# A two-layer encoder on one core: ends of the FFN loops, order of a gated product, index products between two projections, and the final scaling

## The chip, the cores and the metric

The kernel runs on one core of a Trainium2 chip. The metric is device time in microseconds (us), from one launch to its end. Three executions of the kernel before took 2988.56, 2989.19 and 2990.41 us; the median is 2989.19 us.

## The reference

Two layers run over 1024 prompt tokens, 16 meta tokens and 8 sample streams of 16 tokens (1168 tokens together; the kernel pads them to 1170 columns). Layer 0 is a grouped attention over a sliding window; layer 1 lets a light indexer score all keys, and each query attends to its best ones. Each layer ends with a gated FFN whose gate goes through a short causal convolution. A last RMS norm gives the output. All is float32.

```python
def rms_norm(x, g):
    y = x * lax.rsqrt(jnp.mean(x * x, axis=-1, keepdims=True) + EPS)
    return y * g
...
raw = jnp.einsum('bqhe,ble->bqhl', qi, ki) * IDX_DIM ** -0.5          # layer 1, the indexer
score = jnp.einsum('bqhl,bqh->bql', jax.nn.relu(raw), wi) * N_IDX_HEADS ** -0.5
_, idx = lax.top_k(score, topk)
...
def conv_ffn(x, left, g, w_gate, w_up, cw, cb, w_down):
    xn = rms_norm(x, g)
    a = xn @ w_gate
    ap = jnp.concatenate([left, a], axis=1)
    ac = cb + sum(ap[:, j:j + L] * cw[j] for j in range(CONV_W))
    y = (jax.nn.gelu(ac) * (xn @ w_up)) @ w_down
    return y, ap[:, -(CONV_W - 1):]
...
for i in range(DEPTH):
    # attention of layer i, h = h + o @ wo, then
    h = h + conv_ffn(h, ...)
return rms_norm(h, g_final), caches
```

## The kernel before

**Tiling.** Activations stay transposed on the chip: `h` is 128 partitions x 8 slabs x 1170 columns, and the 1170 columns are three chunks of 390 (`NCH`, `CH`). Each float32 operand is split into a high and a low part (`XH` and `XL`, the names xh and xl in the trace), and a product is w_hi times x_hi, w_hi times x_lo and w_lo times x_hi. One product of a 128-column weight tile is thus 8 slabs x 3 x 3 = 72 matmuls. `h` itself is added to bank by bank (`residual`), its squares are gathered in `acc` by VectorE and GpSimd, and the RMS scale is multiplied in later, when a product leaves PSUM (`R`, rms_scale).

**Order.** Every engine has a program of its own, written out by hand, and semaphores join them. SyncE loads weight chunks, GpSimd splits them into w_hi and w_lo, TensorE (PE) multiplies. Products alternate between two sets of PSUM banks, `ps[0]` and `ps[1]`; the semaphore `evac` (printed as gemm_out) says that a set is read out. Two further banks `tb[0]` and `tb[1]` (ps_tr in the trace) take transpositions, and `far`, `near` and `po` serve the attention.

**The gated product.** The first product after each norm is `gemm` with `gate`: for each of the 8 slabs it waits for the low part `xl` of that slab and then issues nine matmuls (L1381). Behind it stands `square_sum` (L1396), then the next product. In front of it ScalarE writes `xh` (L1942) and VectorE `xl` (L2089) and half of the additions to `acc` (L2097).

**The FFN.** 22 tiles of 128 hidden units per layer. A loop iteration makes two tiles: gate product and up product of each (`job`, L1417), with the `down` product of the previous two tiles between (L1433), whose eight outputs are added to `h` on VectorE (L665). For the up product VectorE multiplies the bank by the RMS scale (L740), then by the activated gate `ac` (L744, L747), ScalarE makes the high part `gu_hi`, and VectorE the low part `gu_lo` (L749). After the loop stand 22 transpositions of the convolution context (`ctx_transposes`, L1453, in six groups of up to four, copied out by ScalarE and VectorE in turn), and then the last `down`.

**The index products.** The indexer's scores are 40 chunks of two (head, half) pairs (`index_chunk`, L1697): ScalarE takes the relu, VectorE weighs and adds (L2277, L2280). Ten chunks stand between the matmuls of the projection product `J_MIX`, ten in `J_MIX + 1`, twenty behind, mixed with the eight sample streams (`stream_behind`, L1732, L1733, L1739). `take_qi` (L2254, L2256) reads out the queries that a projection product gave; the chunks of that product's heads need it.

**The end.** After the last `down`: the sum of squares by nine products of one column (L1873), a square root on ScalarE, a reciprocal on VectorE, then 18 groups of four transpositions (L1881, two groups for each of nine row tiles), each scaled by VectorE with the row's RMS scale and the gain (L2487), and a store of 512 KB for each row tile (L1151).

## Time and profile before

| | before |
|---|---|
| median of 3 executions | 2989.19 us |
| the profiled execution, its own time | 2989.44 us |
| its span, first to last instruction | 2987.7 us |
| PE busy | 2881.6 us, 96 % of the span |
| VectorE (DVE) busy | 1521.5 us, 51 % |
| GpSimd (POOL) busy | 902.0 us, 30 % |
| ScalarE (ACT) busy | 676.0 us, 23 % |
| mean granted clock of PE | 0.983 |

Times in the trace are counted from the start of the span. A row names the engine, the line of the kernel, the operation, output and inputs, how many instructions it groups, and in brackets how long the engine stood idle before and what ended that. The granted clock is given as a share of full speed: 1.00 is 2.4 GHz, 0.50 is 1.2 GHz.

### The profile page before, as it was taken

The numbers are of one execution on the slowest core, as the hardware profiler recorded it, in microseconds if no ns is written. First come the engines' busy times: TensorE is split into PE (matmuls) and PEld (weight loads), VectorE is DVE, ScalarE is ACT, GpSimd is POOL, SyncE is SP. The second block draws the span as 40 slices with busy tenths as digits, with TensorE's granted clock in tenths as the row PEclk, the third lists the DMA queues.
The fourth block names the chain that finished last, engine by engine and source line by source line (L and its number), as shares of the span: only waits on it lengthen the run. The fifth ranks groups of instructions, "written<-read, shape, count | busy, mean of one in ns | idle before, by whom it ended". The sixth has DMA issues, their size and how long they took to land. (4 is left out here: it accounts for less than half of the span.)

```text
span 2987.7 us, 47694 instructions
## 1 busy us (share of the span) xinstructions
PE 2881.6 (96%) x18405; PEld 2707.4 (91%) x18405; DVE 1521.5 (51%) x2719; ACT 676.0 (23%) x1324; POOL 902.0 (30%) x861
## 2 busy tenths in 40 slices
PE   7999999999999999999888999999999999999997
PEld 6987798999999999988588777789999999999996
DVE  5046615544444444445588777532644444444445
ACT  3035511000000000013466655532100000000002
POOL 4233333222222222224123754323222222222221
PEclk8999999999999999999999999999999999999998
DMA  4430011111111111114012000021111111111111
GB/s 122 65 96 10 21 29 36 37 37 40 42 42 42 42 42 42 42 35 129 1 35 72 10 11 9 20 79 36 36 43 42 42 36 41 42 42 42 35 35 73
DMA packets 178196, 129.66 MB, mean 43 GB/s; under 512 B 25313, under 2 KB 168353, under 8 KB 177846
## 3 DMA queue, kind: packets, MB, share of 16 engines
q1 hardware_dynamic: 178066, 127.90, 14.9%
q8 instruction: 85, 1.39, 0.2%
q14 instruction: 45, 0.37, 0.0%
HBM read 111.13 MB, written 15.16 MB: 42 GB/s over the span
## 5 line engine op out<-in xcount | busy, mean ns | idle before, releaser
L665 DVE TENSOR_TENSOR h<-h,ps_gemm 128x1170 f32<-128x1170 f32 x192 | 263.7, 1373 | 407.8 <-PE ps_gemm L1433 232.4
L1195 POOL CAST w_hi<-w_raw 128x1024 fp32r<-128x1024 f32 x120 | 125.1, 1042 | 1130.2 <-PE ps_gemm L1417 624.9
L1417 PE MATMUL ps_gemm<-xh,w_hi 128*128 128x390 f32 x1920 | 448.1, 341 | 0.0
L1417 PE MATMUL ps_gemm<-xh,w_lo 128*128 128x390 f32 x1920 | 448.1, 342 | 0.0
L1417 PE MATMUL ps_gemm<-xl,w_hi 128*128 128x390 f32 x1920 | 446.1, 340 | 0.0
L1417 PEld LDWEIGHTS ps_gemm<-xh,w_hi 128*128 128x128 f32 x1920 | 352.5, 189 | 0.0
L1417 PEld LDWEIGHTS ps_gemm<-xl,w_hi 128*128 128x128 f32 x1920 | 349.4, 189 | 0.0
L1417 PEld LDWEIGHTS ps_gemm<-xh,w_lo 128*128 128x128 f32 x1920 | 349.1, 189 | 0.0
L1198 POOL TENSOR_TENSOR w_lo<-w_raw,w_hi 128x1024 fp32r<-128x1024 f32 x120 | 288.1, 2401 | 17.4
L1381 PE MATMUL ps_gemm<-xl,w_hi 128*128 128x390 f32 (+1 forms) x1152 | 272.5, 345 | 0.0
L1433 PE MATMUL ps_gemm<-gu_lo,w_hi 128*128 128x390 f32 x1056 | 248.7, 344 | 0.0
L1433 PE MATMUL ps_gemm<-gu_hi,w_hi 128*128 128x390 f32 x1056 | 247.6, 343 | 0.9 <-DVE h L665 0.9
L1433 PE MATMUL ps_gemm<-gu_hi,w_lo 128*128 128x390 f32 x1056 | 245.8, 341 | 0.0
L740 DVE TENSOR_TENSOR gb<-ps_gemm,rms_scale 128x1170 f32<-128x1170 f32 x44 | 60.6, 1377 | 338.5 <-PE ps_gemm L1417 327.3
L1942 ACT ACTIVATE gu_hi<-gb 128x1170 fp32r<-128x1170 f32 x44 | 52.0, 1182 | 798.0 <-DVE gb L747 798.0
L673 ACT ACTIVATE ac<-ac 128x1184 f32<-128x1184 f32 x44 | 52.6, 1195 | 728.2 <-DVE ac L727 728.2
L1381 PEld LDWEIGHTS ps_gemm<-xl,w_hi 128*128 128x128 f32 (+1 forms) x1152 | 213.6, 192 | 0.8
L1381 PE MATMUL ps_gemm<-xh,w_hi 128*128 128x390 f32 (+1 forms) x768 | 187.7, 354 | 26.6 <-DVE xl L2089 21.6
L1433 PEld LDWEIGHTS ps_gemm<-gu_lo,w_hi 128*128 128x128 f32 x1056 | 194.3, 190 | 0.0
L1433 PEld LDWEIGHTS ps_gemm<-gu_hi,w_hi 128*128 128x128 f32 x1056 | 192.5, 190 | 1.8 <-issue 1.7
L1433 PEld LDWEIGHTS ps_gemm<-gu_hi,w_lo 128*128 128x128 f32 x1056 | 193.4, 190 | 0.0
L1381 PE MATMUL ps_gemm<-xh,w_lo 128*128 128x390 f32 (+1 forms) x768 | 185.3, 350 | 0.0
(393 smaller groups left out, 4346.5 us busy)
## 6 DMA issues: line engine op xcount, KB each, us to landing
w_raw<-in_w_gate SPq DMA_DIRECT2D x44, 512.0 KB, 3.8
w_raw<-in_w_up SPq DMA_DIRECT2D x44, 512.0 KB, 3.8
w_raw<-in_w_down SPq DMA_DIRECT2D x44, 512.0 KB, 3.3
w_raw<-in_w_in_b SPq DMA_DIRECT2D x13, 512.0 KB, 4.1
w_raw<-in_w_qkv_a SPq DMA_DIRECT2D x10, 512.0 KB, 4.0
residual_park<-h SPq DMA_DIRECT2D x1, 4680.0 KB, 13.7
h<-residual_park SPq DMA_DIRECT2D x8, 585.0 KB, 8.2
out<-yt SPq DMA_DIRECT2D x9, 512.0 KB
```

Source lines behind the costliest of these rows:

```text
L665: dve.tensor_tensor(c3(h[:, m, :]), c3(h[:, m, :]), pse(j), ALU.add).then_inc(evac[j % 2], 1)
L673: act.activation(ac[:, 0:GA - 2], ac[:, 0:GA - 2], ACT.Gelu_apprx_tanh).then_inc(gel_done, 1)
L740: dve.tensor_tensor(c3(gb[:]), pse(j), c3(R[:]), ALU.mult).then_inc(evac[j % 2], 1)
L1195: pool.tensor_copy(whi[c % 3][:], raw[c % 2][:]).then_inc(w_hi_done, 1)
L1198: pool.tensor_tensor(wlo[c % 3][:], raw[c % 2][:], whi[c % 3][:].bitcast(F32), ALU.subtract).then_inc(w_split, 1)
L1381: mm = pe.matmul(ps[j % 2][0:n, m, 0:CH], w[:, k, 0:n], x[:, k, m * CH:(m + 1) * CH], start=(k == 0 and w is wh and x is x_hi), stop=(k == ...
L1417: mm = pe.matmul(ps[j % 2][:, m_, 0:CH], w[:, k, :], x[:, k, m_ * CH:(m_ + 1) * CH], start=(k == 0 and w is wh and x is XH), stop=(k == KT ...
L1433: mm = pe.matmul(ps[(j + m_) % 2][:, i_, 0:CH], w[:, m_, :], x[:, u, i_ * CH:(i_ + 1) * CH], start=(u == 0 and w is wh and x is guh), stop ...
L1942: return act.activation(dst, src, ACT.Copy, scale=scale)
```

## The change

1. `gemm` with `gate` issues the 48 matmuls that need only `xh` first (they wait for `xh` slab by slab), and then the 24 matmuls of `xl`. Around norms 1 and 3 VectorE's last addition to `acc` moves from ahead of the eight `xl` to behind the third.
2. `up` multiplies `ac` by the RMS scale ahead of the product's end, and then has one set of three operations (780, 260 and 128 columns) from PSUM to `gb`.
3. The last iteration of the FFN loop is written out. Of the 22 transpositions, eight stand behind its `down`, eight behind its first up product, six behind the last up product; VectorE alone copies them. The last down product (`last_down`) makes the first tile's half of two outputs before it waits for the second tile.
4. The index chunks are divided 10, 20, 10, and one stream stands behind each of chunks 32 to 39. `take_qi` stands three additions earlier on VectorE.
5. At the end, the 18 groups of transpositions go through the first half of the features for all nine row tiles and then through the second half; three groups stand ahead of the sum of squares. That sum takes `acc` and the last squares as two operands, 18 products, in place of GpSimd's last addition. First halves are multiplied by the gain alone and scaled later by ScalarE, in place.

```diff
         def ffn_act(act, copy, l, j0):
...
-                wait_at(act, prod_done, F + 1, 2, i)
+                wait_at(act, evac[ju % 2], ju // 2 + 1, 6, i)
...
             def up(F, u, j, i):
...
-                dve.tensor_tensor(c3(gb[:]), pse(j), c3(R[:]), ALU.mult).then_inc(evac[j % 2], 1)
...
-                dve.tensor_tensor(gb[:, 0:MAIN], gb[:, 0:MAIN], ac[:, 0:MAIN], ALU.mult)
...
+                wait_at(dve, gel_done, F + 1, 2, i)
+                dve.tensor_tensor(ac[:, 0:MAIN], ac[:, 0:MAIN], R[:, 0:MAIN], ALU.mult)
+                dve.tensor_tensor(acs, acs, Rs, ALU.mult).then_inc(ac_scaled, 1)
...
+                wait_at(dve, mm_done, j + 1, 12, i)
+                dve.tensor_tensor(gb[:, 0:2 * CH].rearrange("p (c n) -> p c n", c=2), src[:, 0:2, 0:CH],
+                                  ac[:, 0:2 * CH].rearrange("p (c n) -> p c n", c=2), ALU.mult)
+                dve.tensor_tensor(gb[:, 2 * CH:MAIN], src[:, 2, 0:MAIN - 2 * CH], ac[:, 2 * CH:MAIN], ALU.mult)
...
+            pair(F0 + FT - 2, jb + 12 * (FT // 2 - 2), None, take_ctx)
...
+        MIXED = 3 * MIX
...
-            b = (m - half_c - 4) // 2
-            return b if m >= half_c + 4 and m % 2 == half_c % 2 and b < DEC_BATCH else None
+            b = m - MIXED - 2
+            return b if 0 <= b < DEC_BATCH else None
...
+                g = G_FIN + 9 + tt
+                sp.wait_ge(tr_out[g % 2], g // 2 + 1)
+                sp.wait_ge(fin_scaled, tt + 1)
...
-            add_squares(4)
+            for k in (1, 3, 5):
+                add_one(4, k)
...
+                if gate is not None:
+                    for k in range(KT):
+                        pe.wait_ge(xh_done, gate + k + 1)
+                        for w in (wh, wl):
...
+                    for k in range(KT):
+                        pe.wait_ge(xl_done, gate + k + 1)
+                        for m in range(NCH):
+                            mm = pe.matmul(ps[j % 2][0:n, m, 0:CH], wh[:, k, 0:n], x_lo[:, k, m * CH:(m + 1) * CH],
...
+                ctx_transposes(m // 2, g_ctx, 0)
+                job(c + 3, jl + 9, 0, 0)
+                ctx_transposes(m // 2, g_ctx, 2)
+                job(c + 4, jl + 10, 0, 0)
+                job(c + 5, jl + 11, 0, 0)
+                ctx_transposes(m // 2, g_ctx, 4)
+                last_down(c + 6, jl + 12, gu0 + FT)
+
+            def last_down(c, j, f_done):
...
+                pe.wait_ge(gul_done, f_done - 1)
+                for m_ in range(2):
+                    pe.wait_ge(evac[(j + m_) % 2], (j + m_) // 2)
+                    products(m_, 0)
+                pe.wait_ge(w_split, c + 2)
+                pe.wait_ge(gul_done, f_done)
+                for m_ in range(KT):
+                    if m_ >= 2:
+                        pe.wait_ge(evac[(j + m_) % 2], (j + m_) // 2)
+                        products(m_, 0)
+                    products(m_, 1).then_inc(mm_done, 1)
...
-                m0 = MIX * (j - J_MIX)
+                m0, m1 = ((0, MIX), (MIX, MIXED))[j - J_MIX]
...
-            pe.wait_ge(acc_done, 7 * 5)
...
+            for gi in range(3):
+                turn_final(gi)
+            pe.wait_ge(acc_done, 7 * 4 + 6)
+            pe.wait_ge(sq_done, 8 * 5)
...
+                pe.matmul(far[0][:, tt:tt + 1], x4["acc"][:, c], mean_w[:, 0:1], start=True, stop=False)
+                mm = pe.matmul(far[0][:, tt:tt + 1], x4["sq0"][:, c], mean_w[:, 0:1], start=False, stop=True)
...
+                copy(y, y, rs_f[:, tt:tt + 1]).then_inc(fin_scaled, 1)
...
                 if m in (1, 3):
...
                         low_part(m, k)
+                        if k == 2:
+                            add_square(m, KT - 2)
...
+            for i, (n0, n1) in enumerate(((0, half // 2), (half // 2, 3 * half // 2))):
+                for n in range(n0, n1 - 3):
                     add_scores(n)
                 take_qi(2 + i)
+                for n in range(n1 - 3, n1):
+                    add_scores(n)
...
+                kk, tt = divmod(gi, 9)
...
+                if kk == 0:
+                    dve.tensor_tensor(y, tb[g % 2][:], gain, ALU.mult).then_inc(tr_out[g % 2], 1)
+                else:
+                    dve.scalar_tensor_tensor(y, tb[g % 2][:], rs_f[:, tt:tt + 1], gain, ALU.mult, ALU.mult).then_inc(tr_out[g % 2], 1)
```

PE at the end of layer 1's FFN, before: the end of the last up product (xh, w_lo), the transpositions of the convolution context, and the last down product (gu_hi, gu_lo), whose first matmul waits for the low part of both hidden tiles (hidden_lo_done).

```order
L1417 MATMUL ps_gemm<-xh,w_lo 128x390 x3
...
L1453 MATMUL ps_tr<-ident,conv_ctx 18x128 [waits tr_out_act,conv_step]
L1453 MATMUL ps_tr<-ident,conv_ctx 18x128 x3
...
L1453 MATMUL ps_tr<-ident,conv_ctx 18x128 [waits tr_out_dve]
L1453 MATMUL ps_tr<-ident,conv_ctx 18x128
L1433 MATMUL ps_gemm<-gu_hi,w_hi 128x390 [waits w_split,hidden_lo_done,gemm_out0]
L1433 MATMUL ps_gemm<-gu_hi,w_hi 128x390 x2
L1433 MATMUL ps_gemm<-gu_lo,w_hi 128x390 x3
L1433 MATMUL ps_gemm<-gu_hi,w_lo 128x390 x3
```

The same place in the change.

```order
L1450 MATMUL ps_gemm<-xh,w_lo 128x390 x3
L1518 MATMUL ps_tr<-ident,conv_ctx 18x128 [waits tr_out_act,conv_step]
L1518 MATMUL ps_tr<-ident,conv_ctx 18x128 x3
L1518 MATMUL ps_tr<-ident,conv_ctx 18x128 [waits tr_out_dve]
L1518 MATMUL ps_tr<-ident,conv_ctx 18x128
L1496 MATMUL ps_gemm<-gu_hi,w_hi 128x390 [waits gemm_out0,hidden_lo_done,w_split]
...
L1496 MATMUL ps_gemm<-gu_hi,w_hi 128x390 [waits gemm_out1]
...
L1496 MATMUL ps_gemm<-gu_hi,w_hi 128x390 [waits hidden_lo_done,w_split]
L1496 MATMUL ps_gemm<-gu_hi,w_hi 128x390 x2
L1496 MATMUL ps_gemm<-gu_lo,w_hi 128x390 x3
L1496 MATMUL ps_gemm<-gu_hi,w_lo 128x390 x3
```

Six transpositions are left there, and 18 matmuls of the first hidden tile, nine for each of two outputs, stand ahead of the wait for the second.

PE in the projection product J_MIX + 1, before (kit, qi is an index chunk's half; between two chunks stand nine matmuls of the product).

```order
L1697 MATMUL ps_tr<-kit,qi 128x384 [waits index_relu_done,gemm_out1]
L1697 MATMUL ps_tr<-kit,qi 128x384
L1381 MATMUL ps_gemm<-xh,w_lo 128x390 x3
L1381 MATMUL ps_gemm<-xh,w_hi 128x390 x3
L1381 MATMUL ps_gemm<-xl,w_hi 128x390 x3
L1697 MATMUL ps_gemm<-kit,qi 128x512 [waits index_relu_done]
L1697 MATMUL ps_gemm<-kit,qi 128x512
L1381 MATMUL ps_gemm<-xh,w_lo 128x390 x3
```

The same place in the change.

```order
L1762 MATMUL ps_tr<-kit,qi 128x384 [waits index_relu_done,gemm_out1]
L1762 MATMUL ps_tr<-kit,qi 128x384
L1762 MATMUL ps_gemm<-kit,qi 128x512 [waits index_relu_done]
L1762 MATMUL ps_gemm<-kit,qi 128x512
L1414 MATMUL ps_gemm<-xh,w_lo 128x390 x3
L1414 MATMUL ps_gemm<-xh,w_hi 128x390 x3
L1414 MATMUL ps_gemm<-xl,w_hi 128x390 x3
L1762 MATMUL ps_tr<-kit,qi 128x320 [waits index_relu_done]
L1762 MATMUL ps_tr<-kit,qi 128x320
L1762 MATMUL ps_gemm<-kit,qi 128x320 [waits index_relu_done]
L1762 MATMUL ps_gemm<-kit,qi 128x320
```

Two or three chunks now stand between nine matmuls and the next nine, where one or two stood.

VectorE at the end of the program, before (ctx_rows are the copies of the convolution context, yt the output rows).

```order
L781 COPY ctx_rows<-ps_tr 18x512 [waits pe_transposed] x2
L781 COPY ctx_rows<-ps_tr 18x256 [waits pe_transposed]
...
L665 TENSOR_TENSOR h<-h,ps_gemm 128x1170 [waits gemm_done] x2
L2097 TENSOR_TENSOR acc<-acc,sq 128x1170 [waits squares_added,square_done]
L2480 RECIPROCAL final_scale<-final_scale 128x9 [waits final_roots_out]
L2487 SCALAR_TENSOR_TENSOR yt<-ps_tr,final_scale,gfin 128x512 [waits pe_transposed,final_gain_in,rms_scale_done]
L2487 SCALAR_TENSOR_TENSOR yt<-ps_tr,final_scale,gfin 128x512 [waits pe_transposed] x17
```

The same place in the change.

```order
L666 TENSOR_TENSOR h<-h,ps_gemm 128x1170 [waits gemm_done] x2
L2174 TENSOR_TENSOR acc<-acc,sq 128x1170 [waits squares_added,square_done]
L2572 TENSOR_TENSOR yt<-ps_tr,gfin 128x512 [waits pe_transposed,final_gain_in]
L2572 TENSOR_TENSOR yt<-ps_tr,gfin 128x512 [waits pe_transposed] x2
L2567 RECIPROCAL final_scale<-final_scale 128x9 [waits final_roots_out]
L2572 TENSOR_TENSOR yt<-ps_tr,gfin 128x512 [waits pe_transposed,rms_scale_done]
L2572 TENSOR_TENSOR yt<-ps_tr,gfin 128x512 [waits pe_transposed] x5
L2574 SCALAR_TENSOR_TENSOR yt<-ps_tr,final_scale,gfin 128x512 [waits pe_transposed] x9
```

Nine row halves without the row's scale now stand ahead of the nine that have it; the first store needs the first of these nine, where before it needed the second row half of 18.

## Rows read from the trace of the kernel before

**Rows 1.** The page's first part: busy time and share of each engine.

```profile
PE 2881.6 (96%) x18405; PEld 2707.4 (91%) x18405; DVE 1521.5 (51%) x2719; ACT 676.0 (23%) x1324; POOL 902.0 (30%) x861
```

**Rows 2.** PE's waits: waiting line, releaser, us in total, times, longest.

```profile
PE ps_gemm L1381 <- DVE xl L2089: 21.6, 9, 6.3
...
PE ps_tr L1453 <- DVE ctx_rows L781: 6.7, 2, 6.2
```

**Rows 3.** Timeline, FFN end, layer 0: start, duration, instruction [idle before, releaser].

```profile
1323.91 1.03 PE L1453 MATMUL ps_tr<-ident,conv_ctx 128*18 128x128 f32 x8
1324.18 1.38 DVE L740 TENSOR_TENSOR gb<-ps_gemm,rms_scale 128x1170 f32<-128x1170 f32 x1 [4.89 <-PE ps_gemm L1417]
...
1327.80 1.18 ACT L1942 ACTIVATE gu_hi<-gb 128x1170 fp32r<-128x1170 f32 x1 [7.23 <-DVE gb L747]
...
1329.08 1.38 DVE L749 TENSOR_TENSOR gu_lo<-gb,gu_hi 128x1170 fp32r<-128x1170 f32 x1 [1.43 <-ACT gu_hi L1942]
...
1331.10 3.25 PE L1453 MATMUL ps_tr<-ident,conv_ctx 128*18 128x128 f32 x14 [6.16 <-DVE ctx_rows L781]
...
1338.88 1.37 DVE L665 TENSOR_TENSOR h<-h,ps_gemm 128x1170 f32<-128x1170 f32 x1 [4.24 <-PE ps_gemm L1433]
...
1342.11 1.37 DVE L665 TENSOR_TENSOR h<-h,ps_gemm 128x1170 f32<-128x1170 f32 x1 [1.85 <-PE ps_gemm L1433]
```

**Rows 4.** Timeline, FFN end of layer 1.

```profile
2923.56 1.03 PE L1453 MATMUL ps_tr<-ident,conv_ctx 128*18 128x128 f32 x8
...
2936.88 1.37 DVE L665 TENSOR_TENSOR h<-h,ps_gemm 128x1170 f32<-128x1170 f32 x1 [3.70 <-PE ps_gemm L1433]
```

**Rows 5.** Timeline, a gate's read-out: first and last of its three operations.

```profile
1311.29 0.97 DVE L705 TENSOR_TENSOR ga<-ps_gemm,rms_scale 128x780 f32<-128x780 f32 x1 [5.08 <-PE ps_gemm L1417]
...
1312.51 0.28 DVE L708 TENSOR_TENSOR ga<-ps_gemm,rms_scale 128x128 f32<-128x128 f32 x1
```

**Rows 6.** Timeline, norm 1 and its gated product.

```profile
487.69 1.38 DVE L665 TENSOR_TENSOR h<-h,ps_gemm 128x1170 f32<-128x1170 f32 x1 [11.49 <-PE ps_gemm L1381]
...
492.41 13.28 DVE L2089 SCALAR_TENSOR_TENSOR xl<-h,gains,xh 128x1170 fp32r<-128x1170 f32 x8
...
493.98 1.31 PE L1381 MATMUL ps_gemm<-xh,w_hi 128*128 128x390 f32 x3 [6.33 <-DVE xl L2089]
...
509.05 2.42 PE L1396 MATMUL ps_tr<-acc,mean_weights 128*128 128x390 f32 x6
```

**Rows 7.** Timeline, index products.

```profile
1435.68 1.35 PE L1697 MATMUL ps_tr<-kit,qi 64*128 64x384 f32 x4 [2.42 <-DVE qi L2256]
...
1457.61 1.02 PE L1697 MATMUL ps_gemm<-kit,qi 64*128 64x512 f32 x4
...
1459.44 3.26 DVE L2280 SCALAR_TENSOR_TENSOR scm<-rl,kitok,scm 128x1024 f32<-128x1024 f32 x2 [1.48 <-ACT rl L2017]
...
1464.28 6.63 PE L1697 MATMUL ps_far<-kit,qi 64*128 64x384 f32 x20 [4.92 <-issue]
...
1489.09 1.88 PE L1697 MATMUL ps_far<-kit,qi 64*128 64x448 f32 x8
```

**Rows 8.** Timeline, the last residual and what follows.

```profile
2959.45 1.38 DVE L665 TENSOR_TENSOR h<-h,ps_gemm 128x1170 f32<-128x1170 f32 x1 [1.85 <-PE ps_gemm L1433]
...
2965.05 3.97 PE L1873 MATMUL ps_far<-mean_weights,acc 128*128 128x1 f32 x18 [5.64 <-POOL acc L1178]
...
2971.71 12.69 SPq L1151 DMA_DIRECT2D out<-yt  x9
2972.08 11.91 DVE L2487 SCALAR_TENSOR_TENSOR yt<-ps_tr,final_scale,gfin 128x512 f32<-128x512 f32 x16 [0.46 <-PE ps_tr L1881]
```

**Rows 9.** The page's DMA issues: count, KB each, median us to landing.

```profile
residual_park<-h SPq DMA_DIRECT2D x1, 4680.0 KB, 13.7
```

**Rows 10.** Windows: us, engines' busy us, granted clock, DMA share, GB/s.

```profile
2965.00:2969.00 4.00, 3.95 (x19) 3.98 (x20) 0.00 (x0) 0.00 (x0) 0.00 (x0) 0.50 0.00 0
...
2979.00:2980.00 1.00, 1.00 (x8) 0.72 (x8) 0.91 (x2) 0.00 (x0) 0.00 (x0) 1.00 1.03 426
```

More of the change, by code:

```diff
@@ L680, in ffn_act @@
             for u in range(2):
-                tile(F0 + u, u, None, j0)
-            with act.Fori(0, FT // 2 - 1) as i:
+                tile(F0 + u, u, None, j0 + 1 + 2 * u, j0)
+            with act.Fori(0, FT // 2 - 2) as i:
                 for u in range(2):
-                    tile(F0 + 2 + u, u, i, j0 + 4 + 9)
+                    tile(F0 + 2 + u, u, i, j0 + 4 + 9 + 2 * u, j0 + 4 + 9)
+            jb = j0 + 4 + 12 * (FT // 2 - 2)
+            for u in range(2):
+                tile(F0 + FT - 2 + u, u, None, jb + 9 + 2 * u, jb + 9)
         def ffn_dve(dve, l, j0):
@@ L1443, in ffn, with products, ctx_transposes @@
                     job(c0 + 9, jb + 11, i, 0)
-                it = FT // 2 - 1
-                ctx_transposes(m // 2, g_ctx)
-                down(c0 + 4 + 6 * it, jb + 12 * it, 0, gu0 + FT)
-            def ctx_transposes(l, g0):
-                pe.wait_ge(conv_step, 3 * FT * (l + 1))
-                for gi in range(6):
+                it = FT // 2 - 2
+                c, jl = c0 + 4 + 6 * it, jb + 12 * it
+                job(c, jl, 0, 0)
+                down(c + 1, jl + 1, 0, gu0 + FT - 2)
+                ctx_transposes(m // 2, g_ctx, 0)
[6 more added lines that the diff above has]
+            def last_down(c, j, f_done):
+                def products(m_, u):
+                    wh, wl = whi[(c + u) % 3], wlo[(c + u) % 3]
+                    guh, gul = x3["gu_hi"], x3["gu_lo"]
+                    for w, x in ((wh, guh), (wh, gul), (wl, guh)):
+                        for i_ in range(NCH):
+                            mm = pe.matmul(ps[(j + m_) % 2][:, i_, 0:CH], w[:, m_, :], x[:, u, i_ * CH:(i_ + 1) * CH],
+                                           start=(u == 0 and w is wh and x is guh), stop=(u == 1 and w is wl))
+                    return mm
+                pe.wait_ge(w_split, c + 1)
+                pe.wait_ge(gul_done, f_done - 1)
[9 more added lines that the diff above has]
+                    products(m_, 1).then_inc(mm_done, 1)
+            def ctx_transposes(l, g0, gi0):
+                pe.wait_ge(conv_step, 3 * FT * l + 3 * min(4 * gi0 + 8, FT))
+                for gi in (gi0, gi0 + 1):
                     tr_free(g0 + gi)
@@ L1742, in _ @@
             pe.wait_ge(tos_scaled, 1)
-            for m in range(half_c, NIXC):
+            for m in range(MIXED, NIXC):
                 index_chunk(m)
@@ L1869, in _, with turn_final @@
                 pe.wait_ge(evac[par], (J_FIN - par + 1) // 2)
-            pe.wait_ge(acc_done, 7 * 5)
-            for tt in range(9):
-                c = cols(tt) if tt < 8 else slice(MAIN, MAIN + SAMPLE)
-                mm = pe.matmul(far[0][:, tt:tt + 1], x4["acc"][:, c], mean_w[:, 0:1], start=True, stop=True)
-            mm.then_inc(mm_done, 1)
-            for gi in range(18):
+            def turn_final(gi):
                 g = G_FIN + gi
-                tt, kk = divmod(gi, 2)
+                kk, tt = divmod(gi, 9)
                 c = cols(tt) if tt < 8 else slice(MAIN, MAIN + SAMPLE)
```

105 lines of the change are left out of this document (59 added, 46 removed).

## Prediction

> **What bounds the kernel now.** The page's first part comes first: PE is busy for 2881.6 us of the span, 96 % [rows 1]. A change that leaves PE's work as it is can win only where PE stands still or runs at its low clock. The list of PE's waits says where: it waits 21.6 us for the low parts ahead of a gated product and 6.7 us for copies of the convolution context [rows 2]. The timeline around each edit then shows the path that ends each gap. The profiled execution took 2989.44 us, 0.25 us above the median of 2989.19; the sum below is made against 2989.44. Two measured times of this kernel can be told apart from about 0.2 % on, 6 us.
>
> **FFN ends.** In layer 0 the last up product ends at 1323.91, where the first transpositions start, and the first residual after it starts at 1338.88, 15.0 us later [rows 3]. In between PE stands still for 6.16 us and then issues 14 transpositions in 3.25 us, where eight had taken 1.03: the clock has fallen. The hidden tile's path in the same rows is long: gu_hi starts 3.9 us after the product's end.
>
> In the change 16 of the transpositions stand in earlier places, where PE has products to do on either side. At 1.03/8 = 0.13 us each they put the last product's end off by 2.1 us, to 1326.0. From there VectorE starts after 0.27 us (1324.18 − 1323.91). Its three-operation set from PSUM is priced by a gate's read-out, which has the same shape: from 1311.29 to 1312.79, 1.5 us [rows 5]. About 0.15 to ScalarE, 1.18 for gu_hi, 0.10, and 1.38 for gu_lo [rows 3] make 4.6, with 0.1 to PE 4.7 us. PE meanwhile has six transpositions (0.8) and the first tile's half of two outputs. A whole output takes 3.23 us (1342.11 − 1338.88), so a half takes 1.61 and the two 3.2: PE waits 0.7 us. Another 1.61 finishes the first output. The first residual starts at 6.4 us, 1332.4 in place of 1338.88: −6.5. The second output is one half later, not one whole: −1.6. The rest follows at the pace of before, so **−8.0** for layer 0.
>
> In layer 1 the product's end is 2923.56 and the first residual 2936.88 [rows 4]. The change gives 2923.56 + 2.1 + 6.4 = 2932.1, −4.8, and again −1.6: **−6.4**. The ends of this term: if PE's 0.7 us wait or slow copies bring a low clock for the first products, each end loses 1.5 us; if the wait is nil, each wins 0.7. The price of the copies, six now on VectorE, is nothing while PE has products to do; without that cover it would be a wait like the 6.16 us.
>
> `up` itself, 44 times, adds nothing inside the loop: VectorE multiplies ac while PE is still in the up product, the bank comes free after 1.5 us where one operation took 1.38 [rows 3, 5], and the next product on that bank comes a whole product later. If this cover were gone (ac late by more than a product), each tile would lose time; VectorE, busy for 51 % of the span [rows 1], is far from that.
>
> **Index products.** Chunks change places, and PE's work is the same, so the gain is in four pauses. (a) The first chunk in product J_MIX + 1 waits 2.42 us for the queries [rows 7]; take_qi three additions earlier removes it: −2.4. (b) After the product PE waits 4.92 us, which holds two additions of 3.26 us and then the read-out of the queries; with the read-out ahead of the additions some 1.8 us are left: −3.1. (c) The first five chunks behind the product (x20 is five of four matmuls) took 6.63 us, 1.33 each, and at full clock two take 1.88, 0.94 each [rows 7]: with a shorter pause the clock need not fall, −1.9. (d) The same after the first pause, an estimate from (c) for one chunk and its nine matmuls: −0.6. The sum is **−8.0**. Against it, where three chunks stand in a row the third waits for the first one's relu, at most 0.5 us four times; and the clock may fall in the 1.8 us pause all the same. The ends are −4 and −9.5. Nothing covers the stage behind: it starts when the last scores are there.
>
> **Gated product, norms 1 and 3.** The last residual starts at 487.69, VectorE's eight xl run from 492.41 to 505.69, PE stands still for 6.33 us and starts at 493.98, and the product ends at 509.05 [rows 6]. Norm 3 looks the same; the nine waits of 21.6 us [rows 2] hold both, with the product 0.7 us further behind its last xl there. In the change the 48 matmuls of xh fill the gap (an output of down is 18 matmuls in 3.23 us, 0.18 each, so 8.6 us), but the product still ends after the last xl, and VectorE's work up to it is the same: xl8 at 505.7, then three matmuls, 0.6 us, 506.3 in place of 509.05. That is −2.7 with a full clock, −3.4 in norm 3, −6 for both. But from 496 to 506 PE has only 0.54 us of work for each xl, one per 1.4 us or more, and before, the clock fell around such gaps: the first three matmuls at 493.98 took 1.31 us, where three at 0.18 are 0.54. With a low clock at the product's end the sum of squares (2.42 us) and the first matmuls behind it go slowly: up to 2.4 us more, and about 2 for the next product, so a loss of up to 0.8 each. I take **−2** for both, nearer to the slow case, since that row at 493.98 comes from the same place; ends −6 and +1.5. Norm 0 and norm 2 count nothing: in norm 2 PE has no such wait, in norm 0 the xl come one by one behind the input either way.
>
> **Final scaling.** D is the last residual's start, 2959.45 before. The span ends 28.3 us later. Before: GpSimd's addition ends the 5.64 us wait at D + 5.6, the sums take 3.97, nine scalings of 1.5 us each follow, and the stores go out as rows come ready, the last at 2984.4 [rows 8]. In the change GpSimd's addition is gone. The transpositions of three groups stand first; VectorE gives the third only after its last addition to acc and one scaling (D + 3.5), so the sums start at about D + 4.4. They are twice as many: 7.9 us at the low clock of before (0.50 [rows 10]), 4 at the full one. So the root and the reciprocal are there at D + 9.5 to D + 13.2 (before: D + 10.1). Then seven groups (11.91/16 = 0.74 us each) pass before the first row is whole: first store at D + 14.9 to D + 18.6, before at 2971.71, D + 12.3. From there rows come every 0.74 us, but a store of 512 KB takes 1.23 us at the 426 GB/s of a full window [rows 10], so nine of them queue: 11.1 us and an estimated 2.4 for issue and landing, 13.5. One transfer of 4680 KB, about as much, took 13.7 [rows 9]. The end is D + 28.4 to D + 32.3: 0 to +4. Since the clock was low here before, I take **+3.7**.
>
> A rule bears on this: the Trainium skill, page DMA: Bandwidth & Descriptors, section Specifications, gives some 358 GB/s as the limit between HBM and one core; by it the nine stores (4.72 MB) would take 13.2 us, an estimate, and the sum would be 2.1 us higher. The window at 426 GB/s, stores only, speaks against it here.
>
> **Sum.** −8.0 − 6.4 − 8.0 − 2.0 + 3.7 = −20.7: 2989.4 − 20.7 = 2968.7 us.
>
> **Rivals.**
> Full clock: in norms 1 and 3 and at the end the clock stays up, so these give −6 and 0, and the sum is −8.0 − 6.4 − 8.0 − 6.0 + 0 = −28.4, 2961.0. For it: PE pauses less than before in both places. Against: the single columns of the sums did not raise the clock over 4 us [rows 10]. Chance 0.2.
> Index without gain: the longer rows of chunks wait for ScalarE's relu and the far stage starts slow, so only (a) stays and is partly given back; −1 in place of −8, and norms lose 1.5: 2979. Chance 0.1.
> Slower: the chunks go at the pace of ScalarE and VectorE, not of PE. The last two chunks before took from 1457.61 to 1462.70 until they were added, 5.1 us [rows 7], 2.5 us per chunk. If each of the 20 chunks in J_MIX + 1 took that and not 0.94, the product would end 32 us later, and the kernel would take 3000. The point from which it is slower than before is 0.94 + 20.7/20 = 2.0 us a chunk. For it: two banks alternate, and a chunk waits for the relu of the one two ahead. Against: additions of two chunks take 3.26 us at the widest, 1.6 each, less than nine matmuls and 2.5 chunks give per chunk (1.6), and relus are shorter still. Chance 0.03.
> The change does not do what it says at the end: no crowding, each store as fast as its row, and the end gains 3 us: 2962. Chance 0.07, next to the first rival.
>
> **How the numbers follow.** The forecast, 2968.7 (its own range 2964 to 2974), has 0.6. Of the rest, 0.27 lies at 2961 to 2962, 0.1 at 2979, 0.03 at 3000. The range 2960 to 2977 leaves out the last two and a little below. Faster by over 0.2 % (below 2983.2): 0.93. Within: 0.04, between 2983 and 2995, from the index rival with more lost. Slower (above 2995.2): 0.03.
>
> **What would show it.** The first residual of the last down comes 6.4 us after the last up product's end in both layers, with a PE wait under 1 us. The wait of 2.42 us ahead of the first chunk is gone, and the pause before the far chunks is about 1.8 us. The 6.33 us waits ahead of the gated products are replaced by many short ones, and the product ends 0.6 us (full clock) or 1 us (half) after the last xl. At the end the first store goes out 15 to 19 us after the last residual, and nine stores end 13.5 us later. I am wrong if PE waits for relus inside J_MIX + 1, or if a clock at 0.50 lasts long behind one of the new seams.

## The result

The changed kernel took 2970.48 us (median of four executions, 2970.41 to 2972.05) against 2989.8 (2988.56 to 2991.28, four executions): a ratio of 0.9936, interval 0.9919 to 0.9954, some 19 us less. The profiled execution took 2970.41 us, its span is 2968.6. The forecast was 2968.7 with a range of 2960 to 2977. The sum was near, but two of its terms were not: the index products gave 2.3 us where 8 were forecast, and the gated products gave 3.9 where 2 were.

The table cuts both profiled executions at the same landmarks. A stage's length leaves out where the stage starts, and that matters here: the last residual of norm 1 started between 486.7 and 497.5 us in the profiled executions of the change and of the runs below, with the code up to that point the same in all of them but the one with the old gated product (487.0). So a few microseconds of a whole time say nothing about an edit; the stages say more.

| stage | before | after | difference | forecast |
|---|---|---|---|---|
| start to norm 1's last residual | 487.69 | 486.68 | −1.0 | 0 |
| norm 1: last residual to the product after the sum of squares | 23.32 | 21.64 | −1.7 | −1 |
| layer 0's FFN, to the next sum of squares | 865.05 | 857.37 | −7.7 | −8.0 |
| the product behind that sum of squares to the one behind the scores (index stage) | 119.13 | 116.80 | −2.3 | −8.0 |
| attention of layer 1, to norm 3's last residual | 589.52 | 588.43 | −1.1 | 0 |
| norm 3, as norm 1 | 23.99 | 21.81 | −2.2 | −1 |
| layer 1's FFN, to the last residual | 848.79 | 842.23 | −6.6 | −6.4 |
| last residual to the span's end | 28.25 | 31.69 | +3.4 | +3.7 |

PE's busy time on the page is much as in [rows 1], of a span that is 19.1 us shorter:

```profile
PE 2883.8 (97%) x18423; PEld 2706.7 (91%) x18423; DVE 1532.7 (52%) x2815; ACT 679.5 (23%) x1327; POOL 916.9 (31%) x860
```

So the gain lies in PE's waits. In the list of them (line, releaser, total, times, longest) the waits for `xl` went from 21.6 us [rows 2] to 6.2, and those for the context's copies are gone; waits for `xh` (the 7.4 us lie in norm 0) and for relus (`rl`) are new.

```profile
PE ps_gemm L1402 <- ACT xh L2015: 7.4, 6, 2.6
PE ps_gemm L1407 <- DVE xl L2166: 6.2, 3, 3.0
...
PE ps_far L1762 <- ACT rl L2089: 2.9, 2, 1.7
PE ps_far L1762 <- issue: 1.7, 1, 1.7
...
PE ps_gemm L1762 <- ACT rl L2089: 1.6, 3, 1.2
...
PE ps_gemm L1496 <- DVE gu_lo L757: 1.1, 2, 0.6
```

**FFN ends.** Timeline of the changed kernel at the end of layer 0's FFN (start, duration, instruction, idle before and its releaser):

```profile
1322.97 0.82 PE L1518 MATMUL ps_tr<-ident,conv_ctx 128*18 128x128 f32 x6
...
1323.27 0.97 DVE L751 TENSOR_TENSOR gb<-ps_gemm,ac 128x780 f32<-128x780 f32 x1 [2.50 <-PE ps_gemm L1450]
...
1324.49 0.28 DVE L754 TENSOR_TENSOR gb<-ps_gemm,ac 128x128 f32<-128x128 f32 x1
1324.80 1.19 ACT L2015 ACTIVATE gu_hi<-gb 128x1170 fp32r<-128x1170 f32 x1 [5.52 <-DVE gb L754]
1326.02 1.38 DVE L757 TENSOR_TENSOR gu_lo<-gb,gu_hi 128x1170 fp32r<-128x1170 f32 x1 [1.25 <-ACT gu_hi L2015]
...
1327.55 0.78 PE L1496 MATMUL ps_gemm<-gu_hi,w_hi 128*128 128x390 f32 x3 [0.56 <-DVE gu_lo L757]
1329.45 1.38 DVE L666 TENSOR_TENSOR h<-h,ps_gemm 128x1170 f32<-128x1170 f32 x1 [1.13 <-PE ps_gemm L1496]
...
1331.05 1.37 DVE L666 TENSOR_TENSOR h<-h,ps_gemm 128x1170 f32<-128x1170 f32 x1 [0.23 <-PE ps_gemm L1496]
```

The first residual starts 6.48 us after the last up product's end, where it was 15.0 [rows 3]; the second follows after 1.60. PE stands still for 0.56 us, not 6.16.

**Norms.** The same view around norm 1:

```profile
486.48 0.69 PE L1402 MATMUL ps_gemm<-xh,w_hi 128*128 128x390 f32 x3
486.68 1.37 DVE L666 TENSOR_TENSOR h<-h,ps_gemm 128x1170 f32<-128x1170 f32 x1 [11.49 <-PE ps_gemm L1414]
...
495.45 9.23 DVE L2166 SCALAR_TENSOR_TENSOR xl<-h,gains,xh 128x1170 fp32r<-128x1170 f32 x5
...
500.69 5.39 PE L1407 MATMUL ps_gemm<-xl,w_hi 128*128 128x390 f32 x12 [2.96 <-DVE xl L2166]
505.87 2.91 PE L1429 MATMUL ps_tr<-acc,mean_weights 128*128 128x390 f32 x6
...
508.32 1.01 PE L1414 MATMUL ps_gemm<-xh,w_hi 128*128 128x390 f32 x3
```

PE goes from the last residual's product straight into the products of `xh`. The last `xl` is done at 504.68 (495.45 + 9.23) and the product ends 1.2 us behind it, where it was 3.4 behind [rows 6]. That last `xl` ends 18.0 us after the last residual in both kernels, so moving VectorE's addition shortened nothing; the gain is the product's end. PE's one long wait, of 2.96 us, is for the fifth `xl`: that took 3.83 us beside GpSimd's own addition to `acc`, where the three behind it took 1.43 each. The windows show what the rest costs: after that wait PE runs at half clock up to the sum of squares. (Columns: window, busy time of PE, weight load, VectorE, ScalarE and GpSimd, granted clock, DMA share, GB/s.)

```profile
498.00:500.00 2.00, 0.00 (x0) 0.00 (x0) 2.00 (x1) 0.00 (x0) 1.40 (x1) 1.00 0.00 0
500.00:502.00 2.00, 1.31 (x3) 0.82 (x3) 2.00 (x3) 0.00 (x0) 0.00 (x0) 0.51 0.00 0
...
504.00:506.00 2.00, 2.00 (x7) 1.48 (x6) 0.68 (x1) 0.00 (x0) 0.00 (x0) 0.50 0.00 0
506.00:508.00 2.00, 1.98 (x6) 0.88 (x5) 0.16 (x1) 0.71 (x2) 1.71 (x2) 0.79 0.00 0
508.00:510.00 2.00, 2.00 (x10) 1.73 (x11) 2.00 (x1) 1.62 (x3) 1.71 (x1) 1.00 0.00 0
```

**Index stage.** The reads of the queries come early, as the change says, and the first chunk doesn't wait for them. But ScalarE and PE now wait behind them:

```profile
1421.20 1.37 DVE L2336 TENSOR_TENSOR qi<-ps_gemm,rms_scale 128x1170 f32<-128x1170 f32 x1
...
1422.49 3.03 DVE L2360 SCALAR_TENSOR_TENSOR scm<-rl,kitok,scm 128x896 f32<-128x896 f32 x1
...
1427.67 0.60 ACT L2089 ACTIVATE rl<-ps_gemm 128x512 f32<-128x512 f32 x1 [0.79 <-DVE scm L2360]
...
1428.32 0.81 PE L1762 MATMUL ps_gemm<-kit,qi 64*128 64x320 f32 x4 [1.18 <-ACT rl L2089]
...
1457.19 10.18 DVE L2360 SCALAR_TENSOR_TENSOR scm<-rl,kitok,scm 128x896 f32<-128x896 f32 x9
1457.38 1.77 PE L1762 MATMUL ps_far<-kit,qi 64*128 64x384 f32 x8 [1.72 <-issue]
...
1460.85 0.81 PE L1762 MATMUL ps_far<-kit,qi 64*128 64x320 f32 x4 [1.70 <-ACT rl L2089]
```

ScalarE's relus go to four buffers (`rl`); a relu waits until VectorE has added what the buffer held. Three additions are left behind each read-out, one of them 3.03 us long, and VectorE then has a queue of nine (1457.19, 10.18 us). The pause ahead of the far chunks is 1.72 us, as forecast, but two waits of 1.70 and 1.22 us follow it, and then the clock falls.

PE's waits in the whole stage sum to 10.45 us, where they were 12.43 before; the rest of the 2.3 us, 0.4, is the clock. The two pauses that the change aimed at gave 5.6 us (2.42 to none, 4.92 to 1.72), and the pause behind the last scores shrank by 1.55 (3.15 to 1.60). Against that stand the three waits for relus (1.18, 1.70 and 1.22, 4.1 together) and some 1.1 us in short waits of 0.2 to 0.3 where chunks stand in a row.

**The end.** The first store is issued 18.7 us after the last residual (2936.91), and the nine go out one behind the other:

```profile
2938.38 1.06 PE L1942 MATMUL ps_tr<-ident,h 128*128 128x128 f32 x8 [1.51 <-issue]
...
2954.86 6.75 DVE L2574 SCALAR_TENSOR_TENSOR yt<-ps_tr,final_scale,gfin 128x512 f32<-128x512 f32 x9
...
2955.63 8.85 SPq L1171 DMA_DIRECT2D out<-yt  x9
```

The windows show the sums at half clock and then full transfers:

```profile
2942.00:2944.00 2.00, 2.00 (x11) 2.00 (x11) 0.00 (x0) 0.00 (x0) 0.00 (x0) 0.50 0.00 0
...
2958.00:2960.00 2.00, 1.81 (x12) 1.26 (x12) 1.91 (x3) 0.00 (x0) 0.00 (x0) 1.00 1.03 422
```

From the first store to the span's end it is 13.0 us, against the 13.5 of the working.

### The profile page after: what moved, and what is told of

It reads as the page before. It is cut to its first block and busy times, and to the rows that moved or that the text cites. A ratio compares the mean times of both kernels' runs of the same rounds, so it can differ in the third digit from the quotient of the medians.

```text
span 2968.6 us, 47619 instructions
## 1 busy us (share of the span) xinstructions
PE 2883.8 (97%) x18423; PEld 2706.7 (91%) x18423; DVE 1532.7 (52%) x2815; ACT 679.5 (23%) x1327; POOL 916.9 (31%) x860
## 5 line engine op out<-in xcount | busy, mean ns | idle before, releaser
L1215 POOL CAST w_hi<-w_raw 128x1024 fp32r<-128x1024 f32 x120 | 145.1, 1209 | 1111.8 <-PE ps_gemm L1450 606.9
L1450 PE MATMUL ps_gemm<-xh,w_hi 128*128 128x390 f32 x1920 | 448.5, 341 | 0.0
L1450 PE MATMUL ps_gemm<-xl,w_hi 128*128 128x390 f32 x1920 | 446.1, 340 | 0.0
L1450 PEld LDWEIGHTS ps_gemm<-xl,w_hi 128*128 128x128 f32 x1920 | 349.4, 189 | 0.0
L1414 PE MATMUL ps_gemm<-xl,w_hi 128*128 128x390 f32 x1056 | 246.5, 342 | 0.0
L1466 PE MATMUL ps_gemm<-gu_lo,w_hi 128*128 128x390 f32 x960 | 225.4, 343 | 0.0
L1466 PE MATMUL ps_gemm<-gu_hi,w_hi 128*128 128x390 f32 x960 | 223.9, 341 | 0.0
L1466 PE MATMUL ps_gemm<-gu_hi,w_lo 128*128 128x390 f32 x960 | 223.1, 340 | 0.0
L709 DVE TENSOR_TENSOR ga<-ps_gemm,rms_scale 128x780 f32<-128x780 f32 x44 | 42.7, 971 | 325.0 <-PE ps_gemm L1450 317.1
L1414 PEld LDWEIGHTS ps_gemm<-xl,w_hi 128*128 128x128 f32 x1056 | 193.3, 189 | 0.0
L1466 PEld LDWEIGHTS ps_gemm<-gu_lo,w_hi 128*128 128x128 f32 x960 | 175.9, 189 | 0.0
L1184 POOL CAST w_hi<-w_raw 128x1024 fp32r<-128x1024 f32 (+1 forms) x52 | 53.6, 1031 | 362.7 <-PE ps_gemm L1414 261.3
L1414 PE MATMUL ps_gemm<-xh,w_hi 128*128 128x390 f32 x672 | 159.7, 346 | 3.1 <-issue 1.6
## 6 DMA issues: line engine op xcount, KB each, us to landing
residual_park<-h SPq DMA_DIRECT2D x1, 4680.0 KB, 13.6
```

The costliest lines, as they stand in the source:

```text
L709: dve.tensor_tensor(ga[:, 2:2 + 2 * CH].rearrange("p (c n) -> p c n", c=2), src[:, 0:2, 0:CH], R[:, 0:2 * CH].rearrange("p (c n) -> p c n" ...
L1184: pool.tensor_copy(whi[c % 3][:, :, 0:n], raw[c % 2][:, :, 0:n]).then_inc(w_hi_done, 1)
L1215: pool.tensor_copy(whi[c % 3][:], raw[c % 2][:]).then_inc(w_hi_done, 1)
L1414: mm = pe.matmul(ps[j % 2][0:n, m, 0:CH], w[:, k, 0:n], x[:, k, m * CH:(m + 1) * CH], start=(k == 0 and w is wh and x is x_hi), stop=(k == ...
L1450: mm = pe.matmul(ps[j % 2][:, m_, 0:CH], w[:, k, :], x[:, k, m_ * CH:(m_ + 1) * CH], start=(k == 0 and w is wh and x is XH), stop=(k == KT ...
L1466: mm = pe.matmul(ps[(j + m_) % 2][:, i_, 0:CH], w[:, m_, :], x[:, u, i_ * CH:(i_ + 1) * CH], start=(u == 0 and w is wh and x is guh), stop ...
```

## The experiments

Each starts from the changed kernel.

**Index part undone** (idx_old).

```diff
-        MIXED = 3 * MIX
+        MIXED = 2 * MIX
...
-            for i, (n0, n1) in enumerate(((0, half // 2), (half // 2, 3 * half // 2))):
-                for n in range(n0, n1 - 3):
+            for i in range(2):
+                for n in range(half // 2 * i, half // 2 * (i + 1)):
                     add_scores(n)
                 take_qi(2 + i)
-                for n in range(n1 - 3, n1):
-                    add_scores(n)
...
```

> The changed kernel with the index products and the read-out of the queries divided and placed as before (10, 10, 20 chunks), everything else as in the change. By landmarks the stage from the first matmul of product J_MIX + 1 to the next product takes 62.9 us in the changed kernel and 65.2 before, so theory A (this part of the change is worth 2.3 us, not 8) expects 65 to 66 us for the stage and 2972 to 2974 us in all. Rival B (the part is worth the forecast 8 us, and the shortfall comes from where the stage starts) expects about 70 us for the stage and 2978.

Measured: 2971.53 us (2970.98 to 2971.95). From the product behind norm 2 to the one behind the scores it took 118.72 us, where the kernel before took 119.13 and the change 116.80. By the expectation's landmarks it is 64.8 us, a little under the 65 to 66 of theory A and far from rival B's 70, and PE's waits in the stage are 12.41 us, against 12.43 before. Theory A holds: this part is worth about 2 us.

**Queries read out later** (qi_late, qi_two, qi_one: none, two or one of the group's additions left behind the read-out, where the change leaves three).

```diff
-                for n in range(n0, n1 - 3):
+                for n in range(n0, n1 - 1):
                     add_scores(n)
                 take_qi(2 + i)
-                for n in range(n1 - 3, n1):
+                for n in range(n1 - 1, n1):
                     add_scores(n)
```

> The changed kernel with its 10, 20, 10 chunks, but the queries read out behind all additions of their group, as before. Theory A: the three additions behind an early read-out come late, ScalarE's four relu buffers are full, and PE waits for relus; so with the late read-out the waits of 1.2, 1.7 and 1.2 us for relus go, the pauses of 2.4 and 4.9 us ahead of the first chunk and of the far chunks come back, and the stage takes 62 to 65 us, 2970 to 2973 in all. Rival B: the relu waits come from two or three chunks in a row and stay, the pauses come back on top: 68 us or more for the stage, 2976.

> The changed kernel with the queries read out one addition ahead of the group's end, not three. Theory A: only one addition comes late, so the waits for relus shrink by more than the pauses grow (each by 1.3 to 2.6 us): the stage takes 59 to 62 us, 2967 to 2970 in all. Rival B (chunks in a row are the cause): pauses grow and the relu waits stay, 65 us for the stage, 2973.

> The changed kernel with the queries read out two additions ahead of the group's end. From the first product behind norm 2's sum of squares to the first one behind the scores it took 118.0 us with no addition behind the read-out, 112.8 with one, 116.8 (114 to 117 over four runs) with three. Theory A (pause ahead of the chunks against late additions) expects an optimum between one and two: 111.5 to 114 us. Rival B (any PE wait for relus at the far chunks drops the clock) expects 115 to 117.

Measured, whole times and the index stage:

| additions behind the read-out | time, us | index stage, us | PE's waits in it, us |
|---|---|---|---|
| 0 (qi_late) | 2969.77 (2969.36 to 2971.48) | 118.0 | 11.95 |
| 1 (qi_one) | 2966.77 (2963.72 to 2969.44) | 112.8 | 8.00 |
| 2 (qi_two, one execution) | 2966.99 | 113.6 | 8.34 |
| 3 (the change) | 2970.48 | 116.8 (114.1 to 118.4 in the six other runs with this index stage) | 10.45 (10.44 to 10.46 in the six) |

With none, the pauses of 2.4 and 4.8 us are back and PE's waits for relus inside the product are 0.2 to 0.3 us each, 1.1 together: chunks in a row cost little, and rival B falls. PE's rows of qi_late:

```profile
1426.30 1.65 PE L1762 MATMUL ps_tr<-kit,qi 64*128 64x384 f32 x4 [2.42 <-DVE qi L2336]
...
1464.13 3.70 PE L1762 MATMUL ps_far<-kit,qi 64*128 64x384 f32 x12 [4.84 <-issue]
```

With one, the pause ahead of the far chunks is 2.87 us and no wait for a relu follows it. PE's rows of the run qi_one:

```profile
1460.31 3.31 PE L1762 MATMUL ps_far<-kit,qi 64*128 64x384 f32 x12 [2.87 <-issue]
...
1464.74 0.97 PE L1762 MATMUL ps_far<-kit,qi 64*128 64x320 f32 x4
```

By the expectations' landmarks the stage took 64.2 us in qi_late and 58.9 in qi_one. With the same code the waits repeat within 0.02 us, while the stage's length varies by 4.2 us with the clock behind the far chunks. So the waits show what the read-out's place is worth: one or two additions behind it save 2.1 to 2.5 us of waiting against three, and 3.6 to 4.0 against none. The rest of the 4.0 us between one and three, 1.6, is the clock. The division 10, 20, 10 alone, with late read-outs, changes the waits by 0.5 us (11.95 against 12.41).

**The old end** (final_old).

```diff
+            pe.wait_ge(acc_done, 7 * 5)
...
-                kk, tt = divmod(gi, 9)
+                tt, kk = divmod(gi, 2)
...
-            for gi in range(3):
-                turn_final(gi)
-            pe.wait_ge(acc_done, 7 * 4 + 6)
-            pe.wait_ge(sq_done, 8 * 5)
...
```

> The changed kernel with the end of the kernel before: sum of squares by nine products after GpSimd's addition, row tiles one after the other, no early transpositions. From the last residual's start to the span's end it was 28.3 us before and is 31.7 in the change. Theory A (nine stores queue at the end because whole rows come late) expects 28.3 again and 2967.0 in all. Rival B (the low clock, which depends on what came before, makes the end longer in either order) expects 30 to 32 and 2969 to 2971.

Measured: 2970.54 us (2968.27 to 2975.96); in the profiled execution 28.7 us from the last residual to the end, near the 28.3 of theory A. The whole time, for which theory A expected 2967.0, is that of the change all the same: the profiled execution, the slowest, reached norm 1's last residual at 494.6 us, 8 us later than the change did. So this run's whole time decides nothing; the stage does.

The other runs brought a finding beside it. In idx_old, qi_late and, further below, up_old and down_plain the new end, with no difference in its code, took 27.3 to 28.5 us, not 31.7: there the sums of squares took 4.1 to 4.5 us, not 7.7. One window over qi_late's sums:

```profile
2944.00:2948.00 4.00, 4.00 (x38) 4.00 (x38) 1.04 (x2) 0.39 (x1) 0.00 (x0) 1.00 0.00 0
```

The clock is granted in full there, and was at half in the change. So both ends of the forecast's range for this term (0 to +4) occur.

**Row tiles in order** (final_rows), and with the last squares added by VectorE (final_rows_add).

```diff
-                kk, tt = divmod(gi, 9)
+                tt, kk = divmod(gi, 2)
...
-                if kk == 0:
+                if gi < 3:
```

```diff
-            for gi in range(3):
+            for gi in range(2):
...
+                mm = pe.matmul(far[0][:, tt:tt + 1], x4["acc"][:, c], mean_w[:, 0:1], start=True, stop=True)
...
+            dve.tensor_tensor(x4["acc"][:], x4["acc"][:], x4["sq0"][:], ALU.add).then_inc(acc_done, 1)
```

> The changed kernel with one difference at its end: the 18 row halves come row tile by row tile, not first halves and then second halves; the three early groups, the sum of squares in 18 products and ScalarE's scaling of the early three stay, and VectorE has the same 15 operations after the reciprocal. From the last residual's start to the span's end it is 31.7 us in the changed kernel with the sums at half clock (7.7 us), and it was 27.4 and 28.5 us in two runs whose sums went at full clock (4.1 and 4.4 us). Theory A (the stores queue because no row is whole before the tenth group) expects the first store some 5 us sooner and the end at 28 us with slow sums, 24 to 25 with fast ones. Rival B (VectorE's last operation or the transfers as such set the end) expects 31 to 32 with slow sums and 27.5 to 28.5 with fast ones.

> As the run with row tiles in order, and the last squares are added by VectorE (1.4 us) so that the sum of squares is nine products again; two groups stand early, not three. Theory A expects the sums to start 4.2 us after the last residual and to take 4.0 us at half clock or 2.1 at full, and the end 24 to 26 us after the last residual (22 to 24 at full clock). Rival C (18 products beside an addition saved cost nothing) expects the same end as with 18 products.

Measured: 2968.90 us (2968.03 to 2969.06) and 2966.22 (2964.79 to 2970.16). From the last residual to the end: 28.9 us with the sums at 7.7 us, and 26.1 with the sums at 4.0. The first store of final_rows comes 13.6 us after the last residual (2938.08), not 18.7:

```profile
2951.68 11.64 SPq L1172 DMA_DIRECT2D out<-yt  x9
...
2954.65 8.27 DVE L2576 SCALAR_TENSOR_TENSOR yt<-ps_tr,final_scale,gfin 128x512 f32<-128x512 f32 x11 [0.36 <-PE ps_tr L1943]
```

The order gives 2.8 us back with the sums as slow and as many operations on VectorE; ScalarE scales three halves and not nine, but in the change it was through with all nine (2955.70) as the first store was issued (2955.63). So the queue of stores is shown as a cause. The end was 0.9 us later than theory A expected, since now VectorE's last operation (2962.92) sets it. Nine products at half clock take 4.0 us and 18 take 7.7, and the end of final_rows_add, 0.1 us past the 24 to 26 of theory A, is 2.8 below that of final_rows: rival C falls too.

**The old gated product** (gate_old).

```diff
-                if gate is not None:
-                    for k in range(KT):
-                        pe.wait_ge(xh_done, gate + k + 1)
...
-                    for k in range(KT):
+                for k in range(KT):
+                    if gate is not None:
                         pe.wait_ge(xl_done, gate + k + 1)
...
-                        if k < KT - 1 or m not in (1, 3):
-                            add_square(m, k - 1)
+                        add_square(m, k - 1)
```

> The changed kernel with the gated product slab by slab as before, and VectorE's addition ahead of the eight xl. From the last residual to the next product it took 23.3 (norm 1) and 24.0 us (norm 3) before and 21.6 and 21.8 in the change. Theory A (the xh products fill PE's wait, and the clock falls at the end of the product and takes back about one us of 2.7 and 3.4) expects 23.3 and 24.0 again, 3.9 us more in all; rival B (the gain comes from the addition's place or from the time at which the stage starts) expects 21.5 to 22.5 at one of them.

Measured: 2970.91 us (2970.36 to 2975.55). From the last residual to the next product it took 23.3 us (norm 1) and 23.8 (norm 3), as theory A expects. The run takes both halves of the edit back; that the addition's place isn't what counts is shown by the last `xl`, 18.0 us after the last residual in either kernel. PE waits 6.33 us again:

```profile
493.33 1.31 PE L1402 MATMUL ps_gemm<-xh,w_hi 128*128 128x390 f32 x3 [6.33 <-DVE xl L2154]
```

The whole time hardly moved because the end was 1.5 us shorter in this execution (30.2, its sums 6.3) and the index stage 2.7 us, 114.1, with nothing changed in either: in the index stage the clock stayed up behind the same pauses. The same stretch of gate_old, here, and of the changed kernel, below it:

```profile
1464.00:1466.00 2.00, 0.78 (x10) 0.45 (x6) 1.90 (x4) 1.00 (x3) 0.00 (x0) 1.00 0.00 0
1466.00:1468.00 2.00, 2.00 (x18) 1.09 (x14) 1.90 (x3) 1.68 (x5) 0.00 (x0) 1.00 0.00 0
```

```profile
1462.00:1464.00 2.00, 0.78 (x10) 0.61 (x7) 1.90 (x4) 1.06 (x3) 0.00 (x0) 0.65 0.00 0
1464.00:1466.00 2.00, 2.00 (x12) 0.77 (x10) 1.90 (x4) 1.49 (x4) 0.00 (x0) 0.50 0.00 0
```

**The FFN ends taken apart.** Last down product in whole outputs (down_plain), and the old read-out of the up product (up_old).

```diff
-                pe.wait_ge(gul_done, f_done - 1)
-                for m_ in range(2):
-                    pe.wait_ge(evac[(j + m_) % 2], (j + m_) // 2)
-                    products(m_, 0)
                 pe.wait_ge(w_split, c + 2)
                 pe.wait_ge(gul_done, f_done)
```

```diff
+                dve.tensor_tensor(c3(gb[:]), pse(j), c3(R[:]), ALU.mult).then_inc(evac[j % 2], 1)
...
+                dve.tensor_tensor(gb[:, 0:MAIN], gb[:, 0:MAIN], ac[:, 0:MAIN], ALU.mult)
```

> The changed kernel with the last down product in whole outputs that wait for both hidden tiles, as before; the transpositions stay moved and up stays changed. In the change the first residual comes 6.5 us after the last up product's end and the second 1.6 us later. Theory A expects PE to wait 3.9 us instead of 0.6, the first residual at 8.0 us if the clock stays up and 9 to 10 if it falls, the second 3.2 us after it: each end loses 3 to 4.5 us, so 6 to 9 us in all. Rival B (shorter path of the hidden tile is the whole gain, the order of the halves hardly matters) expects under 2 us in all.

> The changed kernel with the up product read out as before (one operation from PSUM, then two with the activated gate behind it). The path of the last hidden tile is then some 2 us longer. With the order of last_down PE has 4.0 us of work for its wait, so theory A expects PE's wait ahead of the second hidden tile to grow from 0.56 to 2.4 to 2.7 us at each end and the first residual to come 8.4 to 9 us after the last up product's end, not 6.5: 4 to 5 us in all. Rival B (the bank's release, or the loop, costs more) expects the loop's iterations to grow past 77.4 us each.

Measured: 2979.24 us (2976.56 to 2987.59) and 2972.56 (one execution). With whole outputs layer 0's FFN takes 861.4 us, 4.0 more than the change, and layer 1's 848.1, 5.9 more. PE waits 3.87 us and starts at half clock, in layer 0:

```profile
1338.93 1.31 PE L1496 MATMUL ps_gemm<-gu_hi,w_hi 128*128 128x390 f32 x3 [3.87 <-DVE gu_lo L757]
...
1343.72 1.37 DVE L666 TENSOR_TENSOR h<-h,ps_gemm 128x1170 f32<-128x1170 f32 x1 [4.12 <-PE ps_gemm L1496]
```

That is theory A's mechanism, and more than the 6 to 9 us it expected: the halves hold 9.9 of the 14.3 us of both ends. The first residual comes 9.47 us after the up product's end in layer 0 and 10.91 in layer 1, where the granted clock stays at 0.50 from 2929 to 2935. With the old read-out the stages take 860.7 and 844.9 us, 3.4 and 2.7 more than the change. PE's wait is 2.52 us in layer 0, within the expectation, and 1.88 in layer 1; the first residuals come 9.85 and 7.94 us after the product's end. Ahead of the 9.85 the first matmuls take 1.31 us, half clock, as in down_plain; in layer 1 the clock falls only as the first residual starts, and the second comes 2.93 us after it and not 1.61. The loop stays as it was (77.4 us an iteration). In all that is 6.1 us, more than the 4 to 5 expected, by the low clock at both ends. The two parts together make more than the whole, since the wait that is left depends on both. What the moved transpositions give by themselves wasn't tried.

**Both findings together** (best1): one addition behind the read-out, row tiles in order, last squares on VectorE.

> The changed kernel with the two findings together: the queries read out one addition ahead, and the end with row tiles in order and the last squares added by VectorE. Alone they gave 4 us in the index stage and 5.6 us from the last residual to the end (at half clock). Theory A expects both to add up: 2961 to 2963 us. A rival (the shift of one stage changes where the clock falls in the next) expects 2964 to 2967.

Measured: 2965.22 us (2961.33 to 2965.91, five executions), a ratio of 0.9908 to the kernel before, interval 0.9893 to 0.9923; some 5 us below the change. Index stage 111.8 us, end 25.5. The median lies in the rival's band, but neither edited stage shows a loss: the profiled execution (2965.33) reached norm 1's last residual at 492.1 us, 5.4 later than the change did, and norm 3 took 0.6 longer; two executions took 2961.33 and 2961.38. The traces show where the start varies. The executions that reach that residual late have a stretch at half clock from 195 us on: some 7 us of it (qi_one, residual at 489.6), 14 (final_rows_add and best1, 492.2 and 492.1), 21 (final_old, 494.6) and 24 (down_plain, 497.5). The others, at 486.7 to 487.8, have none. The same window of the change and of down_plain:

```profile
200.00:250.00 50.00, 48.93 (x508) 37.87 (x508) 30.36 (x125) 29.20 (x95) 16.47 (x61) 1.00 0.09 30
```

```profile
200.00:250.00 50.00, 49.40 (x425) 37.94 (x427) 26.07 (x110) 24.89 (x81) 14.89 (x53) 0.81 0.09 29
```

## Why the prediction was right, and where it was not

- **FFN ends: right.** −7.7 and −6.6 against −8.0 and −6.4. The step "the first residual starts at 6.4 us" measured 6.48, PE's wait 0.56 us against 0.7, the second residual 1.60 us later against 1.61. Transpositions behind products cost 0.87 us for eight, not 1.03, too little to matter. The price of 1.5 us, taken from a gate's read-out [rows 5], held for the three operations: 1323.27 to 1324.77. In the loop `up` added nothing, as forecast: an iteration takes 77.4 us in both kernels.
- **Index products: the term mis-sized, −2.3 instead of −8.** The pauses (a) and (b) shrank as worked out (2.42 to none, 4.92 to 1.72). The step that failed is the sentence on what stands against it. It looked for the cost in chunks that stand in a row, "at most 0.5 us four times"; the runs show that these cost 0.2 to 0.3 us each. The cost, 4.1 us, was in what the moved read-out is put ahead of: three additions that hold ScalarE's four buffers. That is the question which the prediction didn't ask of the moved step: who waits for the additions that are now behind it. Moved by one addition, the stage gave −6.4 (119.13 to 112.8), nearer to the forecast: 4.4 of it in PE's waits, 1.9 by the clock. Items (c) and (d), 2.5 us by a clock that "need not fall", gave 0.4: it fell in the change and in five of the six runs with this stage, and stayed up in one. The gain of 1.55 behind the last scores wasn't in the sum at all; without it the term would have come to −0.8.
- **Gated products: −3.9 instead of −2, the sign right, the size within its ends (−6 to +1.5).** The product's end came 1.2 us behind the last xl in norm 1, not 0.6 (full clock) or 1. The waits weren't "many short ones" but one of 3.0 us in each norm, ahead of the fifth `xl`. The clock fell, as feared; but the sum of squares took 2.91 us, not 4.8, and the next product started at full clock, so the step "up to 2.4 us more, and about 2 for the next product" was too dear: it cost 0.5 (0.7 in norm 3) and nothing.
- **Final scaling: right, +3.4 against +3.7**, by its own steps: first store at 18.7 us (14.9 to 18.6 forecast), 13.0 us from there (13.5), sums at half clock. Two small misses cancel in it: the reciprocal was done 12.2 us after the last residual, not 13.2, and the seven groups from there to the first store took 6.5 us, not 5.2, with the clock still at 0.50 from 2949 to 2954. The upper end of its range adds up to 32.1, not 32.3. That was the case forecast as the likelier; four runs with the same end had the other, with the end at 27.3 to 28.5 us, and gate_old lay between.
- **Not in the sum:** −1.0 at the start, which lies within what the start varies by, and −1.1 in the attention of layer 1, where the other runs, with the same code there, show −0.1 to −2.9 (586.7 to 589.4 against 589.52). Without these two the change would have been at 2972.5, further from the forecast. Part of the nearness is luck: the index term's 5.7 us too much was made up by 1.9 in the norms and 2.1 in stages that counted nothing.
- **The rule on HBM** (the Trainium skill, page DMA: Bandwidth & Descriptors, section Specifications, some 358 GB/s to one core) would by an estimate have made the stores 2.1 us longer. The trace disagrees: 422 GB/s over two full microseconds, and 13.0 us for all nine from the first issue to the end.

## What to carry to other kernels

A read-out that is moved ahead of queued work helps the engine that waits for it and delays whoever waits for that queue; price both, and try the places between, since here one addition left behind it took 4.4 us off PE's waits, three took 2.0 and none 0.5. Where a bank of stores ends the program, make rows whole one after the other: the order was worth 2.8 us here. And where executions differ at a place far from the edit, compare stages between landmarks, not whole times, and within a stage the waits apart from the clock.
